# A stick-breaking attention layer on 8 cores: where the first keys, the own rows, pair 1's weights and the last output weights stand in the order of work

### Which function is being tuned?

```python
proj = jnp.einsum('bsd,de->bse', x, w_in)
q, k, v, g = jnp.split(proj, 4, axis=-1)          # then split_heads for q, k, v
# per block of 128 queries q0:q1, over keys 0:q1
z = jnp.einsum('bhqd,bhkd->bhqk', qb, kb).astype(jnp.float32) * scale
past = jnp.arange(q1)[None, :] < jnp.arange(q0, q1)[:, None]
log_1mb = jnp.where(past, jax.nn.log_sigmoid(-z), 0.0)
rev_cs = lax.cumsum(log_1mb, axis=log_1mb.ndim - 1, reverse=True)
log_w = jax.nn.log_sigmoid(z) + rev_cs - log_1mb
w = jnp.where(past, jnp.exp(log_w), 0.0)
o = jnp.einsum('bhqk,bhkd->bhqd', w.astype(v.dtype), vb)
# over all heads
y = jnp.einsum('bse,ed->bsd', o * jax.nn.silu(g), w_out)
return layer_norm(DEEPNORM_ALPHA * x + y, ln_g, ln_b)
```

### What was edited?

It changes places, not work. On ScalarE and VectorE the read of the first keys (`k_high(0, 0)`, `k_low(0, 0)`) goes between the first and the second half of the quadrants XD and XC. The cast and the addition of the core's own rows move from between the transfers of w22 and t3 to later places, and their negation behind all the value weights. The negations of pair 1's q and gate weights, and GpSimd's additions to them, move up before the end of the last stage. In the last pair the output weights 4 to 7 are split earlier, the first scores come before pair 6's values, and the output tiles are accumulated in the order 0, 2, 4, 5, 1, 3, 6, 7 in place of 0 to 7.

```diff
-             ("qg", 0, 0), ("qg", 0, 1), ("split_w", 1, (K_, 0)), *stage(X22_T4, 1), ("turn_qg", 0, 0),
-             *stage(X22_T4, 2, 3), ("z", 0, 0), ("v_rest", 0, 0), ("split_w", 1, (QG_, 0)), ("k", 1, (0, 0)),
-             ("split_v", 0, 0), ("z", 0, 1), ("split_w", 1, (QG_, 1)), ("z", 0, 2), ("split_v", 1, 0)]
+             ("qg", 0, 0), ("qg", 0, 1), ("split_w", 1, (K_, 0)), ("split_w", 1, (QG_, 0)), *stage(X22_T4, 1),
+             ("turn_qg", 0, 0), ("split_w", 1, (QG_, 1)), *stage(X22_T4, 2, 3), ("z", 0, 0), ("v_rest", 0, 0),
+             ("k", 1, (0, 0)), ("split_v", 0, 0), ("z", 0, 1), ("z", 0, 2), ("split_v", 1, 0)]
...
-    steps += [("k", p, (0, 1)), ("k_read", p, 0), ("turn_w", o, 0), ("turn_read", o, 0), ("qg", p, 0), ("qg", p, 1),
-              ("add_wo", 0, 0), ("turn_w", o, 1), ("turn_read", o, 1), ("k", p, (1, 0)), ("turn_qg", p, 0),
-              ("add_wo", 1, 0), ("turn_w", o, 2), ("turn_read", o, 2), ("split_wo", 4, 0), ("add_wo", 2, 0),
-              ("k", p, (1, 1)), ("k_read", p, 1), ("add_wo", 3, 0), *values(o), ("gate", o, 0), ("z", p, 0),
-              ("split_wo", 5, 0), ("out", 0, 0), ("out", 1, 0), ("out", 0, 1), ("z", p, 1), ("z", p, 2), ("out", 1, 1),
-              ("split_res", 0, 0), ("out", 2, 0), ("out", 2, 1), ("out", 3, 0), ("out", 3, 1), ("turn_w", p, 0),
-              ("turn_read", p, 0), ("split_wo", 6, 0), ("out", 4, 0), ("out", 4, 1), ("residual", 0, 0),
-              ("turn_w", p, 1), ("turn_read", p, 1), ("split_wo", 7, 0), ("out", 5, 0), ("out", 5, 1),
-              ("turn_w", p, 2), ("turn_read", p, 2), ("out", 6, 0), ("out", 6, 1), *values(p), ("gate", p, 0),
-              ("out", 7, 0), ("out", 7, 1)]
+    steps += [("k", p, (0, 1)), ("k_read", p, 0), ("turn_w", o, 0), ("turn_read", o, 0), ("split_wo", 4, 0),
+              ("qg", p, 0), ("qg", p, 1), ("split_wo", 5, 0), ("turn_w", o, 1), ("turn_read", o, 1), ("add_wo", 0, 0),
+              ("k", p, (1, 0)), ("turn_qg", p, 0), ("split_wo", 6, 0), ("turn_w", o, 2), ("turn_read", o, 2),
+              ("split_wo", 7, 0), ("add_wo", 2, 0), ("k", p, (1, 1)), ("k_read", p, 1), ("z", p, 0), *values(o),
+              ("gate", o, 0), ("z", p, 1), ("z", p, 2), ("add_wo", 1, 0), ("add_wo", 3, 0), ("out", 0, 0),
+              ("out", 0, 1), ("out", 2, 0), ("out", 2, 1), ("turn_w", p, 0), ("turn_read", p, 0), ("out", 4, 0),
+              ("out", 4, 1), ("turn_w", p, 1), ("turn_read", p, 1), ("out", 5, 0), ("out", 5, 1), ("out", 1, 0),
+              ("out", 1, 1), ("turn_w", p, 2), ("turn_read", p, 2), ("split_res", 0, 0), *values(p), ("gate", p, 0),
+              ("out", 3, 0), ("out", 3, 1), ("residual", 0, 0), ("out", 6, 0), ("out", 6, 1), ("out", 7, 0),
+              ("out", 7, 1)]
...
# ScalarE
-            for h in HALVES:
-                x_high(XD, h)
-                x_high(XC, h)
             for t in range(QH):
                 move_v(X11_W11, t)
+            x_high(XD, 0)
+            x_high(XC, 0)
             k_high(0, 0)
+            x_high(XD, 1)
+            x_high(XC, 1)
...
             for h in HALVES:
                 negate_w12_again(h)
-            negate_own()
...
             for h in HALVES:
                 xs_high(S3_T3, h)
                 wv_high(X22_T4, h)
+            negate_own()
...
# VectorE
             for h in HALVES:
                 x_low(XD, h)
                 x_low(XC, h)
+                if h == 0:
+                    k_low(0, 0)
                 x_sums("S1", h)
-            k_low(0, 0)
...
# GpSimd
             add_w22(0)
             for h in HALVES:
                 add_t(S2_T2, WD, h)
+            add_w22(1)
+            for h in HALVES:
+                add_t3(h)
+            for u in range(2):
+                cast_qg(0, u)
+            for h in HALVES:
+                add_t(X22_T4, WC, h)
             pool.dma_start(flat(own_hi[:, :, :]), xT_own).then_inc(own_cast, 16)
-            add_w22(1)
-            for h in HALVES:
-                add_t3(h)
+            for u in range(2):
+                add_qg(0, u)
 
             pool.wait_ge(own_negated, 1)
             pool.dma_start(flat(own_lo[:, :, :]), xT_own, accum_op=ALU.add).then_inc(own_added, 16)
-            for u in range(2):
-                cast_qg(0, u)
-            for h in HALVES:
-                add_t(X22_T4, WC, h)
-            for u in range(2):
-                add_qg(0, u)
             for u in range(2):
                 cast_qg(1, u)
```

More of the change, by code:

```diff
@@ L1310, in _ @@
                 add_t(S2_T2, WD, h)
-            pool.dma_start(flat(own_hi[:, :, :]), xT_own).then_inc(own_cast, 16)
             add_w22(1)
@@ L1314, in _ @@
                 add_t3(h)
-            pool.wait_ge(own_negated, 1)
-            pool.dma_start(flat(own_lo[:, :, :]), xT_own, accum_op=ALU.add).then_inc(own_added, 16)
             for u in range(2):
@@ L1321, in _ @@
                 add_t(X22_T4, WC, h)
+            pool.dma_start(flat(own_hi[:, :, :]), xT_own).then_inc(own_cast, 16)
             for u in range(2):
                 add_qg(0, u)
+            pool.wait_ge(own_negated, 1)
+            pool.dma_start(flat(own_lo[:, :, :]), xT_own, accum_op=ALU.add).then_inc(own_added, 16)
             for u in range(2):
```

### What did one profiled run look like?

One profiled execution on the slowest core, in us unless ns is written; L12 is line 12 of the kernel. 1 busy time (PEld: TensorE's weight loads), 2 busy tenths in 40 slices (PEclk: granted clock), 3 DMA queues, 4 the chain that ended last, 5 costly groups with the idle time before them and its releaser, 6 DMA issues.

```text
span 302.1 us, 3601 instructions; the slowest of 8 cores (290.5 to 302.1 us)
## 1 busy us (share of the span) xinstructions
PE 262.4 (87%) x1296; PEld 219.1 (73%) x1296; DVE 190.3 (63%) x274; ACT 157.5 (52%) x271; POOL 60.7 (20%) x86
## 2 busy tenths in 40 slices
PE   8799179995999999839999999999996799976870
PEld 8578068774888888638888898888885788964650
DVE  0536879406275942691795976958859338648855
ACT  1446662609564012462956749568396067378430
POOL 0000021512220010111422513225123015224000
PEclk9799759997999999987999999999999599999995
DMA  5899759899786426445526828367099828399001
GB/s 44 226 261 322 233 80 211 203 241 208 182 142 131 139 76 204 69 69 179 113 57 208 141 66 217 69 208 140 8 255 276 296 73 148 81 211 187 0 0 71
DMA packets 13553, 45.64 MB, mean 151 GB/s; under 512 B 1504, under 2 KB 1888, under 8 KB 13536
## 3 DMA queue, kind: packets, MB, share of 16 engines
q0 software_dynamic: 7776, 28.32, 44.1%
q1 hardware_dynamic: 5760, 17.11, 18.7%
HBM read 44.89 MB, written 0.52 MB: 150 GB/s over the span
## 4 chain that ended last, share of the span: by engine, by line
PE 56%; DMA 21%; DVE 7%; SPq 6%; ACT 4%; issue 4%; POOL 1%; DVEq 0%; ACTq 0%; POOLq 0%
PE ps L536 20%; PE ps L500 17%; PE ps L560 8%; DMA qg_lo<-in_w_qg 7%; DMA x_quad<-in_xT 5%; DMA own_hi<-in_xT_own 4%; PE ps L644 4%; PE ps L603 3%; PE ps L618 3%; DMA wv_hi<-in_w_v 2%; DMA qg_hi<-in_w_out 2%; SPq L416 2%; DVE keep L1086 2%; PE ps L662 2%; SPq L412 2%
## 5 line engine op out<-in xcount | busy, mean ns | idle before, releaser
L536 PE MATMUL ps<-x_hi,k_slot 128*128 128x512 f32 x224 | 76.7, 403 | 0.0
L536 PEld LDWEIGHTS ps<-x_hi,k_slot 128*128 128x128 f32 x224 | 42.7, 190 | 9.5
L536 PE MATMUL ps<-x_lo,k_slot 128*128 128x512 f32 x112 | 44.5, 398 | 0.0
L1086 DVE TENSOR_TENSOR_SCAN keep<-keep,first 128x512 f32<-128x512 f32 (+1 forms) x24 | 30.7, 1278 | 6.5 <-ACT take L852 6.5
L500 PE MATMUL ps<-wv_hi,x_hi 128*128 128x512 f32 x48 | 19.7, 443 | 10.4 <-DVE k_lo L1048 8.1
L500 PE MATMUL ps<-wv_hi,xs_hi 128*128 128x512 f32 x64 | 25.6, 400 | 3.1 <-ACT xs_hi L700 2.9
L560 PE MATMUL ps<-qg_hi,own_hi 128*128 128x256 f32 x64 | 20.0, 313 | 8.8 <-DMA qg_lo<-in_w_qg 8.8
L500 PE MATMUL ps<-wv_hi,xs_lo 128*128 128x512 f32 x64 | 25.8, 402 | 0.5 <-DVE xs_lo L976 0.5
L1101 DVE TENSOR_TENSOR wt<-ps,wt 128x512 fp32r<-128x512 f32 x24 | 16.5, 687 | 15.1 <-ACT wt L700 15.0
L1289 POOL DMA_DIRECT2D qg_lo<-in_w_qg x16 | 14.1, 879 | 56.6 <-ACT qg_lo L703 56.4
L500 PE MATMUL ps<-wv_lo,xs_hi 128*128 128x512 f32 x64 | 25.4, 397 | 0.0
(11 more groups left out here) (140 smaller groups left out, 597.7 us busy)
## 6 DMA issues: line engine op xcount, KB each, us to landing
qg_hi<-in_w_qg POOLq DMA_DIRECT2D x16, 512.0 KB, 5.1
qg_lo<-in_w_qg POOLq DMA_DIRECT2D x16, 512.0 KB, 6.2
k_raw<-in_w_k SPq DMA_DIRECT2D x8, 512.0 KB, 5.6
x_quad<-in_xT SPq DMA_DIRECT2D x6, 512.0 KB, 13.1
t_sum<-in_w_v POOLq DMA_DIRECT2D x6, 512.0 KB, 7.6
v_half<-in_w_out SPq DMA_DIRECT2D x4, 512.0 KB, 17.6
qg_hi<-in_w_out POOLq DMA_DIRECT2D x4, 512.0 KB, 5.9
x_quad<-in_xT SPq DMA_DIRECT2D x4, 256.0 KB, 9.1
```

Of the source, the lines that this page charges most:

```text
L536: mm = nc.tensor.matmul(ps[:, bank, :], w, x, start=(k == 0 and product == 0), stop=last)
L1086: nc.vector.tensor_tensor_scan(kept, kept, at, 1.0 if c else 0.0, ALU.mult, ALU.max).then_inc(scanned, 1)
```

### What were the times without the change?

| what | value |
|---|---|
| median of 3 runs | 304.07 us |
| profiled execution, its own time | 303.93 us |
| span of its slowest core (core 4) | 302.1 us |
| spans of the 8 cores | 290.5 to 302.1 us |
| TensorE busy | 262.4 us (87%) |
| VectorE, ScalarE, GpSimd busy | 190.3, 157.5, 60.7 us |
| mean granted clock, core 4 | 0.935 |
| moved by DMA | 45.64 MB |

### Faster or slower?

The kernel now needs 4.2% less time.

The changed kernel is faster: the ratio of its time to the time before is 0.958, 95% interval 0.951 to 0.965. Two executions took 290.74 and 290.80 us, where three before took 303.06 to 305.23 us.

A forecast was written before the change was run, and what follows sets the result against it. The prediction took TensorE to bound the kernel, so the change could win only where TensorE stands still. Terms: 4.5 + 3.5 + 5 + 2 - 2 = 13 us, so 291 us, range 285 to 299.

The forecast's parts named there:

- the loss at own_lo: Near 100 us: own_lo, now needed within a few us of its landing, was to cost about 2 us.
- the first step: 28 to 45 us: keys read before the second halves, done near 35.4 instead of 39.25; 4 us, perhaps 1 of slow clock.
- the second gap: 68 to 76 us: S4_W22 waits for xs_hi behind the own rows' negation and cast; moving them gains 3 to 4 us.
- the first gap: 28 to 45 us: X12_W21 waits 8.15 us for the first keys' low part; 4 us less, perhaps 1 of slow clock.
- The forecast's other ground: Ahead of S4_W22: DMA engines are full, 1 MB leaves the stretch, so earlier stages should be fed; no size of its own.
- The gap at pair 6's weights: 219 to 242 us: 4.2 us of TensorE idle that nothing in the diff touches; no gain counted.
- Last pair reordered: 267 to 285 us: three weights steps end 3 us sooner, later output matmuls take back about 1 us; 2 us gained.
- the gain up to pair 0: Before pair 0's q and gate: gains of 4.5 and 3.5 us at two waits, less 2 us for own_lo.
- the one at pair 1: 121 to 139 us: pair 1's negation and 5.36 us DMA, issued 15 us earlier, are hidden; 5 us gained.

### Why was the prediction right, and where it was not?

The prediction was 291 us (285 to 299), and the kernel takes about 291 us: 0.958 of 304 us. The main cause is the one that was named, TensorE's idle time ahead of and just behind pair 0. Over the eight cores the stretch up to pair 0's q and gate fell from 106.3 to 99.1 us and the stretch from there to pair 1 from 28.4 to 21.2 us, while the regular part in the middle stayed at 76.4 us. That is 14.4 us. Two steps were wrong, though: the loss at own_lo did not come, and the last pair lost time in place of winning it. A cost of the first step was left out too, and the sizes of the others made up for it.

- **The first half of the keys is read before the second halves of XD and XC, forecast 4 us and perhaps 1 of clock.** TensorE's wait for the keys' low part fell from 7.2 to 2.7 us in the mean of the cores (8.1 to 3.2 us on the slowest), as calculated. What the forecast left out: VectorE, with its sums and additions still in their old order, now came late with the second half of the keys. In the changed kernel, on core 1, it never paused for more than 0.5 us from 31.5 to 54.9 us, and TensorE got a new wait of 2.0 us in a stretch that was full before. So by the waits this step is worth 2.5 us; with it alone pair 0 started 3.8 us earlier, as a part of the second gap went with it. No clock was won there: products that TensorE starts 0.43 us apart in place of 0.24 us, its lower level, cost 1.6 us between 28 and 60 us in the mean both before and after (their number times 0.19 us).
- **The core's own rows are cast, negated and added later, forecast 3 to 4 us.** TensorE's wait ahead of the stage S4_W22, 1.6 to 4.0 us on the eight cores and 2.6 in the mean, vanished on all of them. The slow clock that followed it (60 to 105 us: 1.2 us in the mean, by the same count) vanished too. The forecast thought of the clock only at the first gap; it came from the second. The forecast's other ground, that less data in a stretch with full DMA engines would feed the stages, is not what did it: with the 0.5 MB cast put back early and only the negation and addition late, nothing was lost (pair 0 at 98.3 us against 99.1), so the gain is ScalarE's order.
- **The low part of the own rows (own_lo) lands near 100 us, just when it is needed, forecast 2 us lost.** Wrong: nothing was lost. It landed at 92.1 to 98.0 us on the eight cores, 3.6 to 4.7 us before TensorE starts pair 0's q and gate, and no core waits for it. On core 1 the addition was issued at 91.0 us and took 5.8 us, where it had taken 8.5 to 8.9 us in the crowded stretch before.
- **Pair 1's q and gate weights are negated and added earlier, forecast 5 us.** Right in kind and undersized: 7.2 us. The 5.36 us transfer went from TensorE's path, and also the 1 us negation and the issue around it. With this part alone the kernel was 4 to 5 us faster. The gap at pair 6's weights, which the forecast counted as untouched, grew by 1.3 us though its code had not changed: the addition that TensorE awaits there took 14.6 us in the mean to land in place of 13.2 us. Why it did is open.
- **Last pair reordered, forecast 2 us faster.** This step failed. The tail grew from 30.4 to 32.4 us, and with this part alone the kernel was slower, ratio 1.0071 (1.0026 to 1.0117). The forecast followed ScalarE, VectorE and TensorE through the new order and not GpSimd. There the addition to output tile 1 had come ahead of pair 6's gate and now comes behind it. GpSimd waits 4.4 us for pair 6's values and then spends 4.5 us on the gate; the addition is issued at 265.3 us, and TensorE stops for 1.7 to 5.4 us (1.5 to 3.7 us before). With the gate moved behind the additions and nothing else changed, the tail fell to 27.4 us and the kernel to 284.25 us, ratio 0.937 (0.929 to 0.945). So the rest of the new order is worth 3 us (30.4 to 27.4) where the forecast had 2, and the place of one step costs 5 us. The largest part of the 3 us that the traces name is TensorE's wait of 2.1 us for the last pair's gate, which stands on all eight cores before and on none after.

The terms add up: 7.2 + 7.2 - 1.3 - 2.0 = 11.1 us for the mean core. For the slowest, where the forecast had 6 + 5 + 2 = 13 us, they are 7.5 + 6.9 - 0.4 - 0.9 = 13.1 us. That agreement is luck: the gain up to pair 0 (7.5 against 6) and the one at pair 1 (6.9 against 5) were 1.5 and 1.9 us larger than forecast, and pair 6's gap and a tail of the wrong sign took back 0.4 and 2.9 us of it.

### What carries over to other kernels?

Where every engine works through its own list, a reordering has to be followed on each engine that has a part in it, the one that is hardly busy too: GpSimd was busy for 62 of 289 us, and one late step ahead of an early one in its queue cost 5 us. Ask of each entry in a queue whether what stands ahead of it can wait on something later; a step with a late user (here a gate used by output tile 6) belongs behind those with an early one. The same holds for VectorE's first reads: the first half of the keys was moved forward in its queue and the second was not, and TensorE waited 2.0 us for it. Where a wait shows up next to a transfer in a stretch with full DMA engines, first try to move only the instruction that waits: here a late negation gave the whole gain, and the cast ahead of it could have stayed.

### What did the runs show of the hardware?

A wait can cost more than its length through the clock. In the kernel before, TensorE stood still for 8.15 us on core 4 and then ran eleven products at the lower of its two levels, 1.2 GHz (granted clock 0.50 from 39 to 44 us, 0.97 from 44 to 50 us). Timeline of TensorE, core 4 (start, us, line, what):

```profile
41.18 0.63 PE L500 MATMUL ps<-wv_lo,x_hi 128*128 128x512 f32 x1
41.61 0.63 PE L500 MATMUL ps<-wv_hi,x_lo 128*128 128x512 f32 x1
...
45.40 0.40 PE L500 MATMUL ps<-wv_lo,x_hi 128*128 128x512 f32 x1
45.64 0.40 PE L500 MATMUL ps<-wv_hi,x_lo 128*128 128x512 f32 x1
```

The starts are 0.43 us apart at first and 0.24 us later. The Trainium skill, page "TensorE: Matmul & The Clock Gate", section "Wait — 56ns, not 53.3ns?", gives 426.7 ns at 1.2 GHz and 215.7 ns at 2.4 GHz for products of 512 columns. The trace agrees at the lower level; at the upper one it differs, and the measurement decides here: these products of float32 parts, each with a weight load of its own, keep 0.23 to 0.24 us.

In the changed kernel, on core 1, seven products still ran at the lower level after the shorter wait of 3.2 us (granted clock 0.57 from 34 to 38 us). But the length of a wait alone does not tell: on cores 0 and 5 of that kernel waits of 1.4 to 3.0 us passed with the granted clock at 1.00 from 31 to 66 us. What is shown is that the slow products behind the second gap went when the gap did.

GpSimd's gate ran slower beside VectorE's scans. In the changed kernel its product into gated_hi took 1.38 us when it overlapped a scan (1.47 us in place of 1.23). With the gate moved behind the additions it met no scan and took 0.46 us. The Trainium skill, page "SBUF — State Buffer", section "SBUF: two separate sides", says that GpSimd and a VectorE instruction with two inputs in SBUF lock each other out of a shared port pair. The trace agrees: the scan reads two tensors in SBUF, and both instructions were stretched. No run here tests that lock by itself. The whole gate took 4.5 us on every core of the changed kernel and 2.8 us with the gate moved, so it was 1.7 us longer just where the addition to tile 1 stood behind it.
